# A decoder layer on eight cores: attention in steps of two heads, allocations rounded to 64 bytes, and matmuls of ones in the estimated waits of TensorE

### Which function is being tuned?

```python
h = x
h = h + 0.5 * swiglu(rmsnorm(h, ffn1_norm), w_gate1, w_up1, w_down1)     # hidden width 2816
z = rmsnorm(h, mix_norm) @ w_in
c_q, c_kv, k_rope, z_pool = jnp.split(z, split_pts, axis=-1)
a = mla_group(c_q, c_kv, k_rope, positions, q_norm, w_q_up, kv_norm, w_kv_up)
#   s = (q_nope . k_nope + q_pe . k_pe) * 192 ** -0.5, causal;  p = softmax(s);  o = p @ v
p = pool_group(z_pool, pool_w, pool_scale)
h = h + jnp.concatenate([a, p], axis=-1) @ w_out
h = h + memory_cross_attention(rmsnorm(h, xattn_norm), rmsnorm(mem, mem_norm), w_mq, w_mkv, w_mo)
h = h + 0.5 * swiglu(rmsnorm(h, ffn2_norm), w_gate2, w_up2, w_down2)
return rmsnorm(h, final_norm)
```

### What does the change do?

A step of attention now holds two heads of one key block: two matmuls of 128 rows, then the two matmuls of 64 rows, which lie in rows 0 to 63 and 64 to 127 of the array and write different banks. Then come two exponentials, and later two value matmuls and two additions to two accumulators. Scores are made two such steps ahead, and a tile's tails come one step behind rather than three. The scheduler counts a 64-row matmul as half its columns and 0.1 us. In the even cores' program the buffers of the exponentials go from 5 to 6, and the reciprocals take the place of the accumulators. Every allocation is rounded up to 64 bytes, which moves all that lies behind the 488-byte table of constants. Before every matmul for which the scheduler estimates a wait of 0.5 us or more, `keep_warm` puts matmuls of ones (384 columns) into a free bank; their number comes from the estimated wait and the estimated busy time of the last 3.4 us.

```diff
--- before.py
+++ after.py
@@ -62,6 +62,20 @@
         self.space = {}
         self.cur = None
         self.head = None
+        self.warm = None
+        self.recent = collections.deque()
+
+    def keep_warm(self, item):
+        t, f = self.start(item), self.free["pe"]
+        if t - f < 0.5:
+            return
+        while self.recent and self.recent[0][1] < t - 3.4:
+            self.recent.popleft()
+        busy = sum(b - max(a, t - 3.4) for a, b in self.recent)
+        need = min(t - f - 0.3, 2.8 - busy) if t - f < 3.4 else t - f - 0.3
+        hook, self.warm = self.warm, None
+        hook(need, t)
+        self.warm = hook
 
     def buf(self, key, space, lo, hi):
         b = self.bufs.get(key)
@@ -121,6 +135,8 @@
         eng, fn, reads, writes, dma, slot, cost, size, table, done = item
         for b in reads:
             assert not b.dead, ("read of overwritten", b.name)
+        if eng == "pe" and self.warm is not None:
+            self.keep_warm(item)
         deps = self.want(item)
         op = Op()
         op.eng, op.fn, op.dma = eng, fn, dma
@@ -142,6 +158,8 @@
                 t += 1.28
             self.free[eng] = t + cost
             op.fin = t + cost + self.LAT[eng]
+            if eng == "pe":
+                self.recent.append((t, t + cost))
         for b in writes:
             for o in b.over:
                 o.dead = True
@@ -393,8 +411,8 @@
             n *= k
         return n
 
-    def mm(out, lhsT, rhs, start, stop, reads, writes):
-        c = cols(out) * (4.0 if out is None or lhsT.dtype == F32 else 1.0) * 0.000419
+    def mm(out, lhsT, rhs, start, stop, reads, writes, share=1.0):
+        c = cols(out) * (4.0 if out is None or lhsT.dtype == F32 else 1.0) * 0.000419 * share + (0.1 if lhsT.shape[0] == 64 else 0.0)
         S.add("pe", lambda e: e.matmul(out, lhsT=lhsT, rhs=rhs, start=start, stop=stop), reads, writes, cost=c)
 
     def act(out, in_, func, reads, writes, **kw):
@@ -434,7 +452,7 @@
 
     def take(nbytes):
         o = at[0]
-        at[0] += nbytes
+        at[0] += -(-nbytes // 64) * 64
         assert at[0] <= 208 * K
         return o
 
@@ -447,10 +465,11 @@
     WQR = WQRf.rearrange("p (c n) -> p c n", c=2)
     POOLWf, BPOOLW = tile("poolw", take(K), K, BF16)
     POOLW = POOLWf.rearrange("p (g n) -> p g n", g=4)
-    ONES, BONES = tile("ones", take(256), 256, BF16)
     IDENT, BIDENT = tile("ident", take(256), 256, BF16)
     TRI, BTRI = tile("tri", take(256), 256, BF16)
+    ONES, BONES = tile("ones", take(256), 256, BF16)
     ONES32, BONES32 = tile("ones32", take(512), 512)
+    FILL = reg(at[0] - 768, 768, BF16)
     SC, BSC = tile("sc", take(NSC * 4), NSC * 4)
 
     kvo = [take(n_kv * K) for _ in range(3)]
@@ -481,7 +500,7 @@
     o_tmp = take(4 * K + 128)
     o_ct, o_st = take(2 * K), take(2 * K)
     o_qnt = take(2 * K)
-    NPT = 6 if late else 5
+    NPT = 6
     NR = 5 if late else 3
     if late:
         o_ring = take(NR * 2 * K)
@@ -491,8 +510,8 @@
         o_outb = [48 * K, 64 * K]
     else:
         o_hn = o_un
-        o_pt, o_acc, o_rc, o_ol = AW + 8 * K, AW + 13 * K, AW + 17 * K, AW + 21 * K
-        at[0] = max(at[0], AW + 25 * K)
+        o_pt, o_acc, o_rc, o_ol = AW + 8 * K, AW + 16 * K, AW + 16 * K, AW + 20 * K
+        at[0] = max(at[0], AW + 24 * K)
         o_qa, o_qpe, o_dy = take(4 * K), take(2 * K), take(4 * K)
         o_ring = take(NR * 2 * K)
         o_px = AW + 8 * K
@@ -516,7 +535,7 @@
     BDY = [sbuf(("dy", g), o_dy + g * K, K) for g in range(4)]
     PT = [tile(("pt", i), o_pt + i * K, K, BF16) for i in range(NPT)]
     ACC = [tile(("acc", i), o_acc + 2 * K * i, 2 * K) for i in range(2)]
-    RC = [tile(("rc", i), o_rc + 2 * K * i, 2 * K) for i in range(2)]
+    RC = [tile(("rc" if late else "acc", i), o_rc + 2 * K * i, 2 * K) for i in range(2)]
     OL = reg(o_ol, 4 * K, BF16).rearrange("p (h t) -> p h t", h=4)
     BOL = [sbuf(("ol", h), o_ol + h * K, K) for h in range(4)]
     PX = reg(o_px, 8 * K, BF16).rearrange("p (k t) -> p k t", k=8)
@@ -531,6 +550,14 @@
     rs_pool = Pool(S, [0])
     pa = Pool(S, range(8), bank_free)
     flag = set()
+
+    def warm(need, t):
+        if not pa.free:
+            return
+        b = min(pa.free, key=bank_free)
+        f = max(S.free["pe"], bank_free(b))
+        for _ in range(int(min(need, t - f - 0.2) / 0.161)):
+            mm(ps[:, b, 0:384], ONES, FILL, True, True, [BONES, BONES32], [BPS[b]])
 
     def setf(name):
         S.defer(lambda: flag.add(name))
@@ -993,56 +1020,62 @@
             yield from wait_for(("q", t), ("pool", t))
 
     sc_attn = float(192.0 ** -0.5)
-    LOOK = 3
+    LOOK = 2
 
     def attn_g(t):
         yield from wait_for(("kv", t), ("q", t))
         nk = 4 * (t + 1)
-        seq = [(h, kb) for h in range(4) for kb in range(nk)]
+        seq = [(p, kb) for p in range(2) for kb in range(nk)]
         pv, info, tails = {}, {}, collections.deque()
 
         def stage_a(i):
-            h, kb = seq[i]
+            p, kb = seq[i]
             n0 = max(0, kb - 4 * t) * 128
-            pt, ptb = PT[cnt["pt"] % NPT]
-            cnt["pt"] += 1
             ks = slice(kb * 128, (kb + 1) * 128)
-            pr = slice(64 * (h % 2), 64 * (h % 2) + 64)
-            b = yield from pa.get()
-            mm(ps[:, b, n0:512], KVN[:, ks], QA[:, h, n0:512], True, False, [BKVN[kb // 4], BQA[h]], [BPS[b]])
-            mm(ps[:, b, n0:512], KR[pr, ks], QPE[pr, h // 2, n0:512], False, True, [BKR[kb // 4], BQPE[h // 2]], [BPS[b]])
-            act(pt[:, n0:512], ps[:, b, n0:512], AF.Exp, [BPS[b]], [ptb], scale=sc_attn)
-            pa.put(b)
-            if kb >= 4 * t:
-                tt(pt[:, n0:n0 + 128], pt[:, n0:n0 + 128], TRI, ALU.mult, [ptb, BTRI], [ptb])
-            info[i] = pt, ptb, n0
+            bs = yield from pa.get(2)
+            for e, b in enumerate(bs):
+                mm(ps[:, b, n0:512], KVN[:, ks], QA[:, 2 * p + e, n0:512], True, False, [BKVN[kb // 4], BQA[2 * p + e]], [BPS[b]])
+            for e, b in enumerate(bs):
+                pr = slice(64 * e, 64 * e + 64)
+                mm(ps[:, b, n0:512], KR[pr, ks], QPE[pr, p, n0:512], False, True, [BKR[kb // 4], BQPE[p]], [BPS[b]], share=0.5)
+            info[i] = []
+            for b in bs:
+                pt, ptb = PT[cnt["pt"] % NPT]
+                cnt["pt"] += 1
+                act(pt[:, n0:512], ps[:, b, n0:512], AF.Exp, [BPS[b]], [ptb], scale=sc_attn)
+                pa.put(b)
+                if kb >= 4 * t:
+                    tt(pt[:, n0:n0 + 128], pt[:, n0:n0 + 128], TRI, ALU.mult, [ptb, BTRI], [ptb])
+                info[i].append((pt, ptb, n0))
 
         def stage_b(i):
-            h, kb = seq[i]
-            pt, ptb, n0 = info[i]
+            p, kb = seq[i]
             if kb == 0:
-                pv[h] = yield from pa.get()
-            b = pv[h]
-            mm(ps[:, b, n0:512], CTR[:, kb * 128:(kb + 1) * 128], pt[:, n0:512], kb == 0, kb == nk - 1, [BCTR[kb // 4], ptb], [BPS[b]])
-            acc, accb = ACC[h % 2]
-            if kb == 1:
-                p0, p0b, _ = info[i - 1]
-                if n0:
-                    cp(acc[:, 0:n0], p0[:, 0:n0], [p0b], [accb])
-                tt(acc[:, n0:512], p0[:, n0:512], pt[:, n0:512], ALU.add, [p0b, ptb], [accb])
-            elif kb > 1:
-                tt(acc[:, n0:512], acc[:, n0:512], pt[:, n0:512], ALU.add, [accb, ptb], [accb])
-
-        def tail(h):
-            rc, rcb = RC[h % 2]
-            acc, accb = ACC[h % 2]
-            b = yield from pa.get()
-            mm(ps[:, b, :], ONES32, acc, True, True, [BONES32, accb], [BPS[b]])
-            act(rc, ps[:, b, :], AF.Ln, [BPS[b]], [rcb])
-            pa.put(b)
-            act(rc, rc, AF.Exp, [rcb], [rcb], scale=-1.0)
-            tt(OL[:, h, :], ps[:, pv[h], :], rc, ALU.mult, [BPS[pv[h]], rcb], [BOL[h]])
-            pa.put(pv[h])
+                pv[p] = yield from pa.get(2)
+            for e in range(2):
+                pt, ptb, n0 = info[i][e]
+                b = pv[p][e]
+                mm(ps[:, b, n0:512], CTR[:, kb * 128:(kb + 1) * 128], pt[:, n0:512], kb == 0, kb == nk - 1, [BCTR[kb // 4], ptb], [BPS[b]])
+                acc, accb = ACC[e]
+                if kb == 1:
+                    p0, p0b, _ = info[i - 1][e]
+                    if n0:
+                        cp(acc[:, 0:n0], p0[:, 0:n0], [p0b], [accb])
+                    tt(acc[:, n0:512], p0[:, n0:512], pt[:, n0:512], ALU.add, [p0b, ptb], [accb])
+                elif kb > 1:
+                    tt(acc[:, n0:512], acc[:, n0:512], pt[:, n0:512], ALU.add, [accb, ptb], [accb])
+
+        def tail(p):
+            for e in range(2):
+                rc, rcb = RC[e]
+                acc, accb = ACC[e]
+                b = yield from pa.get()
+                mm(ps[:, b, :], ONES32, acc, True, True, [BONES32, accb], [BPS[b]])
+                act(rc, ps[:, b, :], AF.Ln, [BPS[b]], [rcb])
+                pa.put(b)
+                act(rc, rc, AF.Exp, [rcb], [rcb], scale=-1.0)
```

(5 more changed lines are left out.)

### What does the profiler show before the change?

How to read it: one execution, slowest core, us unless ns; L and a number is a source line. 1 busy time by engine, 2 the same in 40 slices (tenths; PEclk the granted TensorE clock), 3 DMA queues, 4 the chain that set the end, 5 groups by cost and what they waited for, 6 DMA issues and landing times.

```text
span 2042.5 us, 26214 instructions; the slowest of 8 cores (1987.8 to 2042.5 us)
## 1 busy us (share of the span) xinstructions
PE 1921.9 (94%) x8362; PEld 788.1 (39%) x8362; DVE 1022.4 (50%) x1632; ACT 740.6 (36%) x1255; POOL 174.7 (9%) x332
## 2 busy tenths in 40 slices
PE   5999999989999999999999989999998998799996
PEld 1344544434444444444333433333343222244442
DVE  2265551463523426665565465665655575433335
ACT  3221232264321014543545333455533573311113
POOL 0021111100000100010000000110110000011110
PEclk8899999999999999999999999999999798899998
DMA  8186787744432322554222433553363001344542
GB/s 203 32 158 128 147 161 136 168 132 109 109 56 44 57 49 30 102 109 85 44 43 31 85 81 95 96 87 69 53 125 102 1 1 43 97 71 75 77 65 96
DMA packets 94686, 176.40 MB, mean 86 GB/s; under 512 B 25680, under 2 KB 46544, under 8 KB 93392
## 3 DMA queue, kind: packets, MB, share of 16 engines
q0 software_dynamic: 47232, 100.36, 31.7%
q1 hardware_dynamic: 47312, 74.26, 11.5%
HBM read 255.78 MB, written 19.14 MB: 135 GB/s over the span
## 4 chain that ended last, share of the span: by engine, by line
PE 85%; ACT 5%; DVE 5%; issue 3%; DMA 2%; SPq 1%; DVEq 0%; ACTq 0%; POOL 0%; POOLq 0%
PE ps L398 85%; ACT arena L402 4%; DVE arena L416 2%; DVE arena L406 2%; DMA arena<-wd 1%; ACT L402 1%; DMA arena<-smallc 1%; SPq L224 0%; DMA arena<-w_moR 0%; SPq L430 0%; ACTq L208 0%; DVEq L208 0%; ACT arena L422 0%; DVEq L175 0%; DVE arena L424 0%
## 5 line engine op out<-in xcount | busy, mean ns | idle before, releaser
L398 PE MATMUL ps<-arena 128*128 128x512 bf16 (+3 forms) x8362 | 1921.9, 381 | 107.2 <-DVE arena L406 35.7
L398 PEld LDWEIGHTS ps<-arena 128*128 128x128 bf16 (+1 forms) x8362 | 788.1, 98 | 1240.7 <-issue 444.4
L402 ACT ACTIVATE arena<-ps 128x512 bf16<-128x512 f32 (+2 forms) x677 | 390.7, 584 | 924.5 <-PE ps L398 868.3
L406 DVE TENSOR_TENSOR arena<-ps,arena 128x512 bf16<-128x512 f32 (+1 forms) x396 | 272.9, 691 | 694.1 <-PE ps L398 445.8
L416 DVE SCALAR_TENSOR_TENSOR arena<-ps,arena 128x512 f32<-128x512 f32 (+1 forms) x454 | 306.0, 689 | 143.8 <-PE ps L398 137.2
L406 DVE TENSOR_TENSOR arena<-arena 128x512 f32<-128x512 f32 (+10 forms) x456 | 274.7, 619 | 92.0 <-ACT arena L402 57.7
L402 ACT ACTIVATE arena<-arena 128x512 bf16<-128x512 f32 (+2 forms) x417 | 246.8, 624 | 177.8 <-PE ps L398 71.8
L416 DVE SCALAR_TENSOR_TENSOR arena<-arena 128x512 bf16<-128x512 f32 (+2 forms) x236 | 160.2, 728 | 55.9 <-ACT arena L402 36.9
L430 POOL DMA_DIRECT2D arena<-wgu x110 | 58.3, 530 | 1328.2 <-PE ps L398 1293.6
L430 POOL DMA_DIRECT2D arena<-wd x160 | 85.4, 535 | 455.4 <-PE ps L398 455.4
L422 ACT CAST arena<-ps 128x256 bf16<-128x256 f32 (+1 forms) x94 | 44.1, 477 | 114.0 <-PE ps L398 110.1
(11 more groups left out here) (15 smaller groups left out, 17.4 us busy)
## 6 DMA issues: line engine op xcount, KB each, us to landing
arena<-wgu POOLq DMA_DIRECT2D x110, 512.0 KB, 5.2
arena<-wd POOLq DMA_DIRECT2D x160, 160.0 KB, 3.3
arena<-win_s SPq DMA_DIRECT2D x46, 256.0 KB, 3.2
arena<-x SPq DMA_DIRECT2D x16, 512.0 KB, 5.5
arena<-x SPq DMA_DIRECT2D x8, 1024.0 KB, 11.3
arena<-wo_s SPq DMA_DIRECT2D x24, 256.0 KB, 2.6
arena<-xk_s SPq DMA_DIRECT2D x24, 256.0 KB, 2.6
arena<-vo_s SPq DMA_DIRECT2D x24, 256.0 KB, 2.7
```

What stands on the lines that cost most here:

```text
L398: S.add("pe", lambda e: e.matmul(out, lhsT=lhsT, rhs=rhs, start=start, stop=stop), reads, writes, cost=c)
L402: S.add("act", lambda e: e.activation(out=out, in_=in_, func=func, **kw), reads, writes, cost=0.17 + cols(out) * 0.00085, table=table)
L406: S.add(eng, lambda e: e.tensor_tensor(out=out, in0=in0, in1=in1, op=op), reads, writes, cost=c)
```

### How fast was the old version?

| | before |
|---|---|
| time, median of 3 runs | 2039.23 us (2038.88 to 2039.92) |
| profiled execution | 2044.05 us, span of its slowest core (core 5, odd) 2042.5 us |
| spans of the odd cores | 2033.2 to 2042.5 us, granted clock 0.966 to 0.975 |
| spans of the even cores | 1987.8 to 1994.6 us, granted clock 0.960 to 0.963 |
| TensorE of core 5 | busy 1921.9 us (94%), 8362 matmuls, idle 107.2 us |
| VectorE, ScalarE of core 5 | busy 1022.4 us, 740.6 us |
| chain that ended last | PE 85%, ACT 5%, DVE 5%, issue 3%, DMA 2% |

### Faster or slower?

Faster: a run takes 3.6% less time than it did.

The kernel after takes 1966.08 us (median), the one before on the same chip 2039.06 us: a ratio of 0.9644, 95% interval 0.9616 to 0.9672, or 73 us.

A forecast was written before the change was run, and what follows sets the result against it. The prediction took TensorE to bound the kernel: 2039 - 42 (attention under FFN) - 15 (tile 7) - 10 (matmuls of ones) = 1972 us, with 2 us off the gain for banks: 1974 us. Range 1942 to 2010 us.

The forecast's parts named there:

- the main step: Two-head attention steps: halved passages and shared 64-row time take 0.20 us off a step, to 0.63 us.
- 2 us for their banks: Attention: taken off the gain because two score banks are taken at once, 2 us.
- 10 us from the matmuls of ones: Whole kernel: matmuls of ones recover part of the 69 us put on the clock, 10 us net.
- nothing from the rounding: Buffer allocations: rounding gains nothing, since FFN matmuls already run at 0.214 us.
- Two 64-row matmuls share their time: Attention steps: if two 64-row matmuls run in parallel, another 0.107 us comes off a step.
- The passage between the forms: Attention steps: going into and out of the 64-row form costs about 0.19 us; halving passages saves 0.095 us a step.
- 42 us under FFN: Tiles 5 and 6: about 208 attention steps under FFN work, each shorter by 0.20 us, gain 42 us.
- 15 us for tile 7 alone: Tile 7's 128 steps, mostly alone: alternating accumulators bring VectorE's additions from 0.87 to about 0.71 us, gaining 15 us.
- the price of the lower clock: Whole kernel: the mean clock of 0.966 costs about 0.034 x 2042 = 69 us.
- the estimate could push work back: Where estimated waits aren't real, matmuls of ones delay work; part of the slower case, 2052 us; slower had chance 0.06.
- The odd cores stay the slowest: Odd against even cores: even cores shed 240 x 0.20 = 48 us from a lower start, so odd ones stay slowest.

### Why was the prediction right, and where it was not?

The kernel took 1966 us where 1974 us was forecast (1942 to 2010 us). The mechanism of the main step held; that the sum came so close is partly luck. It had 42 + 15 = 57 us from the two-head steps, less 2 us for their banks, 10 us from the matmuls of ones and nothing from the rounding. The runs gave about 74 us from the steps, about 5 us from the rounding, and a loss of 6 to 9 us from the matmuls of ones.

**The cause of the gain is the two-head step, and in it the place of the 64-row matmuls.** Without the matmuls of ones the kernel took 1960.55 us, against 2034.14 us with the rounding alone: 74 us for the two-head steps, more than the 73 us of the whole change. With the two 64-row matmuls of a step pulled apart, and all else nearly as in the new kernel, 65 us of that were gone again (2031.18 us). Where the attention of tile 7 runs alone, two heads take 1.71 us before, 1.71 us with the pair pulled apart, 1.50 us with the pair in the same rows and 1.29 us in the new kernel. The prediction read the cause from the number of matmuls in full windows: 101 in 25 us with attention, 117 without, which it put down to a passage into and out of the 64-row form and to two half-height matmuls run one after the other.

**Two 64-row matmuls share their time: right.** With both put into rows 0 to 63, so that odd heads use the even head's rotary part, and nothing else moved, the kernel was 28 us slower. The records of the 300 of them covered 90.7 us and not 59.2 us, 0.21 us a pair. The prediction had 0.107 us for each of 336 steps, 36 us; some of that is hidden.

**The passage between the forms costs time: right, 0.19 us foreseen for each.** With the two pulled apart the kernel was 65 us slower than the new one, where 0.2 us on 336 steps says 67 us. Of these, 37 us are the difference to the kernel with both next to each other in the same rows, and belong to the saved passages, 0.22 us each.

**42 us under FFN, 15 us for tile 7 alone: the first was too small, the second fits at full clock, for another reason.** The loads for 64 rows mark where attention begins and where tile 7 begins. With the rounding alone (core 7), and then with the two-head steps and no matmuls of ones (core 1):

```profile
959.50 0.09 PEld L398 LDWEIGHTS ps<-arena 64*128 64x128 bf16 x1 [0.42 <-issue]
...
1564.01 0.09 PEld L398 LDWEIGHTS ps<-arena 64*128 64x128 bf16 x1 [0.42 <-issue]
```

```profile
958.54 0.10 PEld L416 LDWEIGHTS ps<-arena 64*128 64x128 bf16 x2 [0.42 <-issue]
...
1506.35 0.10 PEld L416 LDWEIGHTS ps<-arena 64*128 64x128 bf16 x2 [0.42 <-issue]
```

The slowest odd core of each kernel by stages, in us:

| kernel | until the first 64-row matmul | tiles 5 and 6 (until the first of tile 7) | tile 7 (until its last) | rest |
|---|---|---|---|---|
| before | 964.0 | 609.4 | 128.1 | 341.0 |
| rounding alone | 959.5 | 604.5 | 129.2 | 338.6 |
| two-head steps, no matmuls of ones | 958.5 | 547.9 | 103.7 | 346.2 |
| matmuls of ones from 100 us on | 957.3 | 547.5 | 101.3 | 340.0 |
| after | 974.1 | 546.9 | 101.4 | 342.2 |

Tiles 5 and 6, whose 208 steps lie under FFN work, gained 57 us (604.5 to 547.9; 56 to 63 us between any two odd cores), not 42. The steps themselves are 208 x 0.21 = 44 us; TensorE's idle time in the stretch fell by 7 us (29.2 to 21.9), and some 20 matmuls of other work, 4 us, came to lie behind it. The forecast counted only the first.

For tile 7 the prediction made VectorE's additions the limit at 0.71 us a step. Alternating between two accumulators, they ran every 0.61 us, and TensorE stayed the limit at 0.645 us a head. On the odd core that had the full clock throughout this stretch before, it went from 118.0 to 101.3 us: 17 us for the 15 foreseen. The 128 steps of 0.21 us make 27 us; most of the other 10 went to 16 more matmuls of other work and some 30 matmuls of ones in the stretch. On the slowest core 10 us more came from the clock, which the sum did not have: its first part ran partly at the lower clock before (51 matmuls in 25 us at 0.53), as on two of the other three odd cores; with the two-head steps it ran at 1.00 on all four, even without matmuls of ones. Why the clock fell there was not tried. The 2 us for the banks no run shows.

**10 us back from the matmuls of ones: wrong, and the step that failed is the price of the lower clock.** The prediction took the whole distance of the mean clock from 1, 0.034 x 2042 = 69 us, as time lost, of which 10 us net would come back. The matmuls of ones did raise the mean clock from about 0.97 to 0.99, in the old attention and in the new, and neither kernel became faster: 2040.55 us against 2034.14 us, 1966.08 us against 1960.55 us. The table has both sides. From tile 7 on, where the granted clock rose from 0.97 to 1.00 and in the rest from 0.92 to 0.98, they gave back 6 us. Before attention they cost 16 us (958.5 to 974.1; 13 us in the mean of the odd cores). At the start the loss is seen: 177 of them are in the first 100 us on estimated waits that were really shorter, and hold the third tile's norm back by 13 us. Leaving those out gives 1954.66 us; attention then begins as early as without any, and the stages behind keep their gain. That the estimate could push work back was named in the prediction; that it would outweigh the clock was not. The stages have the later ones gain 6 to 9 us from tile 7 on; by the measured times alone, 1954.66 against 1960.55 us, whether they pay stays open within the intervals.

**Rounding, nothing foreseen: too small.** Alone it took 0.9974 of the time before (0.9951 to 0.9997), about 5 us. The forecast took 0.214 us a matmul under FFN for the floor, from 117 in 25 us; over 200 us of FFN it was 0.217 us before (920 matmuls) and 0.216 us with the rounding (926).

**The odd cores stay the slowest: right, only just.** With the two-head steps and no matmuls of ones the even cores took 1938 to 1946 us, against 1976 to 1985 us with the rounding alone: about 39 us for the steps, where 48 us were foreseen. Their slowest ends 10 us ahead of the slowest odd one.

### What carries over to other kernels?

Count matmuls in windows where TensorE is full, with and without the suspect: the missing slots price a change of form that busy time hides, and two half-height matmuls set next to each other in different rows then pay twice, once for the passage and once for the overlap, 0.21 us a pair each. Don't price a lower clock by its distance from full speed: here raising the mean from 0.97 to 0.99 gave back 6 us of a supposed 69. Matmuls put into estimated waits are free only where the wait is real: the 177 in the first 100 us cost more than all the others won, so test them by stage. And read a stage between two marks of the same work, not between two times: the same window of time holds different work in two kernels.

### What did the runs show of the hardware that was not expected?

An addition of 128 x 512 in f32 takes 0.69 us in the records, yet those that alternate between two accumulators follow each other every 0.61 us (12 in 7.32 us), and those on one accumulator, each waiting for the one before, every 0.87 us: two accumulators in turn are worth 0.26 us an addition on VectorE.

A matmul stream at the same granted clock of 1.00 ran 0.65% faster (926 for 920 in 200 us) when buffers started at multiples of 64 bytes. Which of the moved buffers does it was not tried.

The passage between 128-row and 64-row matmuls is not seen as idle time: it lengthens the time that the records of both groups cover, by 25 us each when the pairs are pulled apart, and TensorE's busy time as a whole by 36 us. A step of two heads shows it bare: 1.71 us with two passages into the 64-row form and back, 1.50 us with one.
